# Transposed activations by transfers, float32 gate sums from three bf16 parts, and a new placement of all stages

## What was changed

- `xt`: the eight TensorE transposes per tile through a PSUM bank, and ScalarE's copy from that bank into `hT` (stage `hT`), are replaced by one transposing transfer per tile from SyncE's queue, `hb` to `hT`. `hb` still has one buffer. Its next writers, VectorE's `hb` of the next tile and ScalarE's `xsq` of the next block (which uses it as a dump), wait for the transfer to land; so do the projections and `ab`.
- `tiny`: the four float32 matmuls per block (cumulative sums of the gate and the block's sum) become twelve bf16 matmuls. GpSimd first splits the gate into three bf16 parts, each the rounded rest of the parts before it (new stage `gsp`, four small operations, each behind the other). The masks are stored in bf16 as well.
- All slots and ranks are given anew, also the order of projections, the edges and the weight loads.

```diff
@@ tables (of about 40 lines)
-HEAD = {"block": [-0.25, 0, 0], "token": [-8.25, -8.25, 0], "tile": [0, 0, 0, 0, 0]}
+HEAD = {"block": [4, 0.75, 0], "token": [-14.75, -5, 0.75], "tile": [0.5, 0, 0, 0, 0]}
...
-TOKENS = {"xsq": (-7.5, 0.5, 7), "hb": (13, 3.75, 8), "xt": (15.75, 3.25, 7), "hT": (16.25, 5.75, 2),
...
-          "xrs": (5, 20.25, 1), "ab": (25.25, 23.25, 5), "abe": (27.75, 18, 0), "gexp": (29.25, 8.25, 6),
-          "gg": (29.5, 1.25, 0), "tiny": (28.75, 2.5, 2), "egx": (30, 5.5, 3)}
+TOKENS = {"xsq": (-5, 0.5, 1), "hb": (10, 5.75, 4), "xt": (6.25, 6.75, 6), "cm": (37.5, 3.5, 7),
...
+          "tiny": (29.75, 4.75, 4), "gsp": (28.5, 4.25, 7), "egx": (32.25, 0.25, 3)}
@@ SyncE
+                elif st == "xt":
+                    w.wait_ge(s["hb"], first_tile(b) + x + 1)
+                    if b >= 2:
+                        w.wait_ge(s["ring"], used(b - 2))
+                    e.dma_start_transpose(out=hT[b % 2][:, :, x * 128:(x + 1) * 128], in_=hb[:]).then_inc(s["d_hT"], 16)
@@ TensorE
-                if st == "xt":
-                    w.wait_ge(s["hb"], first_tile(b) + x + 1)
-                    out = bank(st, b, x)[:].bitcast(BF16)
-                    for k in range(8):
-                        ins = e.transpose(out=out[:, k * 128:(k + 1) * 128], in_=hb[:, k * 128:(k + 1) * 128],
-                                          identity=ident[:])
-                    ins.then_inc(s["ring"], 1)
...
-                    w.wait_ge(s["hT"], first_tile(b) + ntile(b))
+                    w.wait_ge(s["d_hT"], 16 * (first_tile(b) + ntile(b)))
...
+                    def sums(where, lhsT, rhs):
+                        for k in range(3):
+                            ins = e.matmul(where, lhsT=lhsT(k), rhs=rhs(k), start=k == 0, stop=k == 2)
+                        return ins
+                    part = lambda k: gp[:, k, 0:n]
+                    sums(out[:, 0:n], lambda k: mi, part)
+                    sums(out[:, n:2 * n], lambda k: sl, part)
+                    ins = sums(out[0:n, 32:160], part, lambda k: mi)
...
-                    e.matmul(out[:, 0:n], lhsT=mi, rhs=g, start=True, stop=True)
-                    e.matmul(out[:, n:2 * n], lhsT=sl, rhs=g, start=True, stop=True)
-                    e.matmul(out[0:n, 32:160], lhsT=g, rhs=mi, start=True, stop=True)
-                    e.matmul(out[:, 2 * n:24], lhsT=cs(C_ONE, 1).to_broadcast([128, 128]), rhs=gseg[:] if b == 0 else g, start=True,
-                             stop=True).then_inc(s["ring"], 1)
...
+                        ins = sums(out[:, 2 * n:24], lambda k: ones_bf[:, 0:1].to_broadcast([128, 128]), part)
@@ ScalarE
-                    if b:
-                        w.wait_ge(s["ring"], taken("xt", b - 1, ntile(b - 1) - 1))
+                    w.wait_ge(s["d_hT"], 16 * first_tile(b))
...
-                elif st == "hT":
-                    w.wait_ge(s["ring"], taken("xt", b, x))
-                    e.copy(out=hT[b % 2][:, :, x * 128:(x + 1) * 128],
-                           in_=bank("xt", b, x)[:].bitcast(BF16).rearrange("p (k i) -> p k i", k=8)).then_inc(s["hT"], 1)
@@ VectorE
-                    if x:
-                        w.wait_ge(s["ring"], taken("xt", b, x - 1))
+                    w.wait_ge(s["d_hT"], 16 * (first_tile(b) + x))
@@ GpSimd
+                elif st == "gsp":
...
+                    e.tensor_copy(out=gp[:, 0, 0:n], in_=g).then_inc(s["gp"], 1)
+                    w.wait_ge(s["gp"], 3 * b + 1)
+                    e.tensor_tensor(out=gr[:, 0:n], in0=g, in1=gp[:, 0, 0:n], op=ALU.subtract).then_inc(s["gr"], 1)
+                    w.wait_ge(s["gr"], b + 1)
+                    e.tensor_copy(out=gp[:, 1, 0:n], in_=gr[:, 0:n]).then_inc(s["gp"], 1)
+                    w.wait_ge(s["gp"], 3 * b + 2)
+                    e.tensor_tensor(out=gp[:, 2, 0:n], in0=gr[:, 0:n], in1=gp[:, 1, 0:n], op=ALU.subtract).then_inc(s["gp"], 1)
```

More of the change, by code:

```diff
@@ L17 @@
 NLEV = 6
[L21 to L24, removed]
+C_PMS, C_SMS, C_ONE, C_SEG = 0, 128, 256, 257
+C_KEEP = 261
+C_ID, C_PNG, C_SNG, C_PMI, C_PSL, C_SMI, C_SSL = range(261, 261 + 7 * 128, 128)
+C_TOT = 261 + 7 * 128
 P_LN, P_GN, P_CA, P_CQ, P_AL, P_DT = 0, 8, 9, 21, 69, 73
@@ L34, in make_consts @@
     c[:, C_ONE] = 1.0
-    for base, neg, segsz in ((C_PMI, C_PNG, 128), (C_SMI, C_SNG, 32)):
+    for mi, ms, sl, neg, segsz in ((C_PMI, C_PMS, C_PSL, C_PNG, 128), (C_SMI, C_SMS, C_SSL, C_SNG, 32)):
         same = (idx[:, None] // segsz) == (idx[None, :] // segsz)
         incl = (idx[None, :] >= idx[:, None]) & same
-        c[:, base:base + 128] = incl
-        c[:, base + 128:base + 256] = (idx[None, :] > idx[:, None]) & same
-        c[:, base + 256:base + 384] = (idx[:, None] > idx[None, :]) & same
+        c[:, mi:mi + 128] = incl
+        c[:, ms:ms + 128] = (idx[None, :] > idx[:, None]) & same
+        c[:, sl:sl + 128] = (idx[:, None] > idx[None, :]) & same
         c[:, neg:neg + 128] = np.where(incl, 0.0, -1e30)
@@ L51 @@
 LOAD = {
-        "wc": [-97.15, -91.6, -81.65, -67.45, -32.25, -23.35, -16.6, -16.5, -13.7, -11.75, -2.75, 0.75, 1.1, 1.45, 2.9, 5.1, 6.3, 11.8, 12.4, 12.95, 13.15, 13.75, 14, 16.75, 18.05, 21.2, 24.85, 25.4, 26.75, 28.75, 29.85, 30.4, 35.45, 36.05, 39.35, 49.65, 57.55, 58.35, 59.05, 63]}
-FIRST = {"s0": (44.5, 6), "sbs": (65.25, 3), "s3x": (81.5, 5), "osx": (83.75, 0), "so": (84.75, 0)}
-HEAD = {"block": [-0.25, 0, 0], "token": [-8.25, -8.25, 0], "tile": [0, 0, 0, 0, 0]}
-TAIL = {"block": [0, -0.25], "token": [0, 0], "tile": [0, -0.25, -0.25, -0.25, 0]}
-PAIRS = {"q": [0, 3, 4.25, 10, 17.75, 21], "g": [6.5, 8.5], "z": [5.75, 13.25], "c": [23.5, 27.75],
-         "x": [26.25, 32.25], "b": [31.25, 47]}
+        "wc": [-91.9, -88.85, -83.2, -78.15, -53.9, -47.85, -44.3, -44.15, -40.75, -40.45, -39.65, -36.45, -23.6, -16.15, -7.7, -2.6, 3.35, 3.4, 5.35, 9.7, 9.9, 11.2, 11.2, 11.8, 12, 23, 24.1, 26.55, 32.8, 33.75, 34.2, 34.4, 44.65, 48, 50.65, 51.05, 51.6, 53.35, 57.05, 66.3]}
+FIRST = {"s0": (63.5, 2), "sbs": (69.75, 3), "s3x": (80.5, 5), "osx": (83.5, 8), "so": (88.75, 8)}
+HEAD = {"block": [4, 0.75, 0], "token": [-14.75, -5, 0.75], "tile": [0.5, 0, 0, 0, 0]}
+TAIL = {"block": [-0.25, -0.25], "token": [0.5, -0.25], "tile": [-0.25, -0.25, -0.25, -0.25, -0.5]}
+PAIRS = {"q": [-0.25, 3.25, 4.25, 9.5, 18.25, 20.25], "g": [4.75, 10.75], "z": [5.75, 13.75], "c": [23.5, 28],
+         "x": [26.75, 31.25], "b": [29.75, 44.75]}
 CHUNK = {"q": [20, 22, 24, 26, 16, 18], "g": [28, 30], "z": [12, 14], "c": [4, 6], "x": [8, 10], "b": [0, 2]}
@@ L66 @@
 NSTG = 5
-TOKENS = {"xsq": (-7.5, 0.5, 7), "hb": (13, 3.75, 8), "xt": (15.75, 3.25, 7), "hT": (16.25, 5.75, 2),
-          "cm": (35.25, 5.5, 3), "dexp": (43, 2, 5), "ctw": (28.25, 1, 1), "cbl": (33.5, 0.75, 6),
-          "xrs": (5, 20.25, 1), "ab": (25.25, 23.25, 5), "abe": (27.75, 18, 0), "gexp": (29.25, 8.25, 6),
-          "gg": (29.5, 1.25, 0), "tiny": (28.75, 2.5, 2), "egx": (30, 5.5, 3)}
[L72 to L76, removed]
@@ L78 @@
-START = 47
[L79 to L101, removed]
+TOKENS = {"xsq": (-5, 0.5, 1), "hb": (10, 5.75, 4), "xt": (6.25, 6.75, 6), "cm": (37.5, 3.5, 7),
+          "dexp": (43.5, 3, 3), "ctw": (25.75, 23, 2), "cbl": (31.25, 7.5, 0), "xrs": (0.75, 14.75, 6),
+          "ab": (25.25, 15, 1), "abe": (27, 26.75, 7), "gexp": (28.75, 0, 0), "gg": (29, 24.75, 0),
+          "tiny": (29.75, 4.75, 4), "gsp": (28.5, 4.25, 7), "egx": (32.25, 0.25, 3)}
@@ new lines @@
+SINGLE = ("xrs", "gsp", "ab", "abe", "gexp", "gg", "tiny", "egx", "ctw", "cbl")
+AFTER = {"mm1": (0, 9), "ev": (2, 5), "hin": (-0.5, 6), "hout": (2, 3), "tap": (2.75, 2), "conv0": (4.25, 5),
+         "conv1": (4.5, 4), "silu": (8.25, 6), "xtap": (1, 1), "xconv": (3.5, 7), "mixa": (8.5, 7), "uh": (53.75, 7),
+         "tq": (80.5, 0)}
+START = 47
+INVERSE = {"qsq": (-2.1, 7), "kv": (-2.4, 1), "ksq": (-1, 7), "nrm": (0.55, 2), "gtn": (1.9, 0), "kk": (-7, 6),
+           "gts": (5.3, 4), "kd": (4.35, 0), "vs": (4.45, 1), "q0": (4.45, 1), "kq": (9.95, 0), "t0": (6.95, 2),
+           "q0t": (8.2, 4), "p0": (8.85, 6), "attn": (13.4, 8), "fa": (11.8, 7), "mg": (24.1, 1), "mge": (25.45, 7),
+           "mx": (26.15, 5), "mxe": (27.5, 1)}
@@ new lines @@
+INVERSE1 = {"qsq": (-1.5, 4), "kv": (0.05, 1), "ksq": (1.9, 2), "nrm": (2.55, 4), "gtn": (2.9, 6), "kk": (0.4, 4),
+            "gts": (3.75, 6), "kd": (4.1, 3), "vs": (4.6, 1), "q0": (6.3, 1), "kq": (11.6, 7), "t0": (8.55, 2),
+            "q0t": (9.15, 2), "p0": (10.6, 2), "attn": (10.7, 1), "fa": (8.65, 6), "mg": (24, 4), "mge": (23.35, 6),
+            "mx": (25.05, 7), "mxe": (25.95, 6)}
+LEVEL = {"lv": (11, 12.25, 15, 18.25, 20.25, 21), "lve": (12.75, 14.5, 17.75, 20.75, 21.5, 21.75)}
+LEVEL1 = {"lv": (10.25, 12.5, 13.5, 14.5, 19, 22.5), "lve": (11, 12.75, 15.5, 17, 19.75, 21.5)}
@@ new lines @@
+RECUR = {"s1k": (24.45, 7), "r": (25.1, 4), "s1q": (31.75, 4), "ov": (31.95, 3), "s2": (29.9, 0), "z": (31, 3),
```

(72 more changed lines are left out.)

## The computation

```python
h = rmsnorm(x, ln_pre)                       # (B, T, 1024)
proj = jnp.einsum('btd,dp->btp', h, w_in)    # contraction over the 1024 features
b_a, c_a, x_a, z_a, qkv, z_g, a_dec, b_beta = jnp.split(proj, splits, axis=-1)
...
g = -jnp.exp(a_log) * jax.nn.softplus(a_dec + dt_bias)      # float32 gate, 4 heads
...
gb = jnp.cumsum(blocks(g), axis=-1)          # sums of the gate inside a block
diff = gb[..., :, None] - gb[..., None, :]
decay = jnp.where(incl, jnp.exp(jnp.where(incl, diff, 0.0)), 0.0)
```

## Baseline

| what | value |
| --- | --- |
| time, median of 3 runs | 1924.11 us (1803.35 to 1968.78) |
| profiled execution, its time | 1803.88 us |
| span of its slowest core | 1802.3 us |
| cores, span and granted TensorE clock | 1791.6 to 1802.3 us, 0.972 to 0.980 |
| PE busy | 1684.6 us (93%) |
| DVE busy | 1602.9 us (89%) |
| ACT busy | 1290.1 us (72%) |
| POOL busy | 950.6 us (53%) |
| 16 DMA engines, DMA from SyncE and ScalarE queues | 19.5% of the span |
| 16 DMA engines, DMA from GpSimd | 11.5% of the span |

### One profiled run, no edit

The page is one execution under the profiler, slowest core; times in us unless marked ns, Lnnn a source line. Parts: engine busy times, 40 slices in busy tenths (PEclk is TensorE's granted clock), DMA queues, the critical chain, the costliest instruction groups (busy, mean ns, idle before and its releaser), DMA issues.

```text
span 1802.3 us, 67118 instructions; the slowest of 8 cores (1791.6 to 1802.3 us)
## 1 busy us (share of the span) xinstructions
PE 1684.6 (93%) x22268; PEld 1323.5 (73%) x22268; DVE 1602.9 (89%) x3891; ACT 1290.1 (72%) x3012; POOL 950.6 (53%) x1485
## 2 busy tenths in 40 slices
PE   1689999999999999999999999999999999999983
PEld 1567777777787777777877787778777777787761
DVE  3689999999999999999999999999999899999972
ACT  2557777777777777777777777777777777787641
POOL 1144566555555665555556555555566565555551
PEclk9789999999999999999999999999999999999986
DMA  8832223332332233323222333232223322322122
GB/s 266 254 113 72 49 72 84 84 73 72 84 73 56 66 84 84 72 72 84 72 61 67 84 84 73 72 84 72 58 64 84 84 72 72 84 73 60 38 59 67
DMA packets 46091, 148.73 MB, mean 83 GB/s; under 512 B 5428, under 2 KB 11192, under 8 KB 45752
## 3 DMA queue, kind: packets, MB, share of 16 engines
q1 hardware_dynamic: 36392, 110.35, 19.5%
q0 software_dynamic: 9360, 34.08, 11.5%
HBM read 108.50 MB, written 35.92 MB: 80 GB/s over the span
## 4 chain that ended last, share of the span: by engine, by line
PE 61%; ACT 12%; issue 10%; DVE 9%; DMA 4%; POOL 1%; ACTq 1%; SPq 0%; DVEq 0%; POOLq 0%
PE ps_pP L587 33%; PE ps_pT L779 6%; PE ps_pO L779 4%; ACT sb_GTi L830 4%; PE ps_pL L668 3%; ACT sb_pq L890 2%; PE ps_pT L683 2%; DVE sb_accq L991 2%; PE ps_pP L578 2%; DVE sb_hb L953 2%; ACT sb_accq L849 2%; ACT L872 2%; PE ps_pL L673 1%; PE ps_pS L731 1%; DVE sb_vs L1053 1%
## 5 line engine op out<-in xcount | busy, mean ns | idle before, releaser
L587 PE MATMUL ps_pP<-sb_hT,sb_w_in_bf 128*128 128x256 bf16 (+1 forms) x8448 | 999.8, 274 | 27.4 <-ACT sb_pre L839 12.7
L587 PEld LDWEIGHTS ps_pP<-sb_hT,sb_w_in_bf 128*128 128x128 bf16 x8448 | 798.9, 99 | 127.2 <-issue 33.7
L991 DVE SCALAR_TENSOR_TENSOR sb_accq<-sb_pre,sb_prm,sb_accq 128x256 f32<-128x256 f32 (+1 forms) x1188 | 527.6, 507 | 34.5 <-ACT sb_accq L849 32.4
L890 ACT CAST sb_pq<-ps_pL 128x512 bf16<-128x512 f32 (+1 forms) x325 | 179.2, 551 | 44.3 <-PE ps_pL L673 43.5
L839 ACT COPY sb_pre<-ps_pP 128x512 f32<-128x512 f32 (+1 forms) x198 | 117.6, 594 | 102.3 <-PE ps_pP L587 101.6
L849 ACT ACTIVATE sb_accq<-sb_pre,sb_prm 128x256 f32<-128x256 f32 (+1 forms) x396 | 182.3, 521 | 6.2 <-ACT sb_pre L839 0.4
L1290 POOL TENSOR_TENSOR sb_rstd<-sb_va,sb_pw 128x1 f32<-128x1 f32 x65 | 35.8, 550 | 233.8 <-DVE sb_va L1128 233.8
L1282 POOL TENSOR_TENSOR sb_ff<-sb_fb,sb_pw 128x4 f32<-128x4 f32 x65 | 71.7, 1103 | 156.1 <-DVE sb_fb L1116 156.1
L1242 POOL TENSOR_TENSOR sb_qsq<-sb_qkvT 128x512 bf16<-128x512 bf16 x65 | 67.7, 1042 | 136.9 <-ACT sb_qkvT L856 136.9
L856 ACT ACTIVATE sb_qkvT<-sb_accq 128x512 bf16<-128x512 f32 (+1 forms) x198 | 126.1, 637 | 7.3 <-DVE sb_accq L991 4.5
L796 ACT ACTIVATE sb_hb<-sb_xt 128x1024 bf16<-128x1024 f32 x65 | 68.7, 1057 | 63.1 <-DMA sb_xt<-xp 57.6
(11 more groups left out here) (190 smaller groups left out, 3558.3 us busy)
## 6 DMA issues: line engine op xcount, KB each, us to landing
sb_xt<-xp SPq DMA_DIRECT2D x32, 1024.0 KB, 7.7
sb_xres<-xp POOLq DMA_DIRECT2D x64, 512.0 KB, 6.1
yp<-sb_xres SPq DMA_DIRECT2D x64, 512.0 KB, 3.0
sb_cb<-rows SPq DMA_DIRECT2D x32, 512.0 KB, 4.2
sb_xres<-w_in SPq DMA_DIRECT2D x14, 512.0 KB, 8.3
sb_yt<-w_in SPq DMA_DIRECT2D x6, 512.0 KB, 8.1
sb_stA<-w_in SPq DMA_DIRECT2D x6, 512.0 KB, 8.3
sb_stB<-w_in SPq DMA_DIRECT2D x6, 512.0 KB, 7.1
```

The source lines that it names most:

```text
L587: ins = e.matmul(bank(kind, b, k)[:, hf * nt(b):(hf + 1) * nt(b)], lhsT=w_in_bf[:, kk, c * 128:(c + 1) * 128], rhs=hT[b % 2][:, kk, 0:nt(b ...
L890: e.copy(out=pq[x % 2][:, 0:n].rearrange("p k h i -> p (k h i)"), in_=pL[:, 0:256 * n]).then_inc(s["lqe"], 1)
L991: e.scalar_tensor_tensor(out=av[:, c], in0=pv[:, c, :, j:j + ln], scalar=cqw_t[:, c0 + c, j:j + 1], in1=av[:, c], op0=ALU.mult, op1=ALU.ad ...
```

## Timing with the edit

The changed kernel took 1816.92 us (median of 5 runs), the kernel before 1803.35 us beside it.

What follows compares the result with a forecast made beforehand. TensorE was taken as the limit; 64 to 76 us off it, about 2 to 2.3 us a block, would leave it level with VectorE, so about 50 us gained from 1803.88 us: 1752 us, range 1712 to 1815 us.

Steps and rivals of the forecast that it cites:

- TensorE sets the pace before: Steady stretch of the kernel before: TensorE is the limit, busy 1501.35 of 1520 us, with VectorE close behind at 1417.83.
- 64 to 76 us off TensorE: Transposes of hb (41.0 or about 29 us) and float32 gate sums (49.8 us) go, bf16 matmuls (15 us) come in.
- the forecast 15 us: Gate sums on TensorE: twelve bf16 matmuls cost about 0.45 us in each of 33 blocks, 15 us in all.
- Transfers land within the 7 us between the two writes of `hb`: Single hb buffer: its two writes lie 5.75 slots, some 7 us, apart, and a transfer was taken to land within that.
- The single buffer: Strongest way to a slower kernel: with 10 us transfers VectorE stands about 3 us a block, 96 us, for about 1850 us.
- The time of a block, about 47 us: Steady stretch before: a block of 256 tokens takes about 47 us, with some 46.4 us of TensorE and 43.8 of VectorE.
- Neither engine at 99%, and about 50 us gained: After the change VectorE (43.8 us a block) stands level with TensorE (44.2), so neither reaches 99% and about 50 us come.
- Nothing leaves VectorE: VectorE's work per block: the change takes nothing off it, so it stays at 43.8 us a block.
- GpSimd's four small operations have room: The gate split on GpSimd: its four small operations were said to have room; no cost was given.
- ScalarE is not the limit: ScalarE loses its copies into hT, which was to help the order, but it isn't the limit; no size given.

## Review

### Why the prediction was wrong

The main cause: the change took 1.5 us of work a block off TensorE, and VectorE became the limit at once. It had far less room than expected, and the new placement used up more than that room. It set convolution instructions of VectorE beside GpSimd products that hold them up, so that VectorE was busy 48.9 us in a block and no longer 47.9. The proof that the limit moved is a pair of runs. With the last tap of half of the q/k/v convolution left out, six VectorE instructions of 0.39 us less per block, the kernel before stayed as it was (ratio 0.9991) and the changed one gained 50 us (1817 to 1767 us).

Point by point:

- **TensorE sets the pace before: right.** It was busy 98.7% of the middle of the run, and less VectorE work left the time where it was.
- **64 to 76 us off TensorE: a little too much.** Its busy time fell by 60.9 us. The transposes and float32 sums were 90.8 us, as read; the bf16 sums that replace them cost 28.1 us and not the forecast 15 us.
- **Transfers land within the 7 us between the two writes of `hb`: right.** They took 3.1 us, and VectorE did not wait for them in the steady stretch. The single buffer was no danger there.
- **The time of a block, about 47 us: wrong.** I divided the stretch by 32 blocks, and it holds only 29.6. The true figure was 51.4 us, with 50.8 us of TensorE and 47.9 us of VectorE. This scaled both engines alike and did not by itself spoil the forecast.
- **Neither engine at 99%, and about 50 us gained: the first step that failed.** By its own figures this let VectorE be busy 43.8 of some 45.5 us, 96%. VectorE was busy 94 to 95% where it set the pace: in the changed kernel 48.9 of 51.7 us, and 48.0 of 50.7 us in a run with GpSimd's squares of q replaced by a fill that reads nothing. The other 2.8 us of a block are waits of at most 1.2 us, for TensorE and in dependent chains, and gaps between instructions. VectorE's 47.9 us from before plus these 2.8 us make 50.7 us a block; against 51.4 us that is 0.7 us, an estimate made after the fact of 22 us over 32 blocks, and not 50. The run with the fill, in which VectorE had 48.0 us of work, ended 14 us under the kernel before.
- **"Nothing leaves VectorE", and nothing was to be added: the second step that failed.** The 1.0 us that came to a block is an estimated 32 us over 32 blocks, about as much as the first step was off, and enough to turn 22 us of gain into a loss of 10; measured were 14. The convolution instructions that ran beside GpSimd's 128x512 products took 0.95 to 1.65 us and not 0.48 us, and there were 92 of them and not 60; the group cost 40.2 us more, with 22.3 us given back by the scaling into `hb`. That such collisions cost time nearly one for one is seen in the run with the fill: it took 33.8 us off that group and 30 us off the time.
- **GpSimd's four small operations have room: right by its busy time, but their wait was put at nothing.** In the middle 1000 us of the changed kernel TensorE waited 11.3 us for them, 0.6 us a block. The time fell by 30 us in the run with the fill while this wait stayed (12.3 us), so it wasn't what set the pace there. With the new operations in the order of the kernel before (1827 us) TensorE waited 18.5 us in 1000 for them, its largest wait, and 75.8 us in a first try with the split behind two longer GpSimd operations, which took 1988 us.
- **ScalarE is not the limit: right, and for another reason than given.** Its lost copies (65.5 us) came back as table loads (82 us). Taking these loads away again brought nothing (1825 against 1817 us).
- **The changed operations or the new placement?** Not separated in full. The added long convolution instructions come from the placement: with the operations in the order of the kernel before there were 59. But there the time was 1827 us, with a block at 51.3 us, TensorE's waits for the split, and 21 us lost at the start. A placement that avoids both, an earlier turn for VectorE's emptying of the bank, and each of the two changed operations alone were not run. Of the 12 us by which the profiled span grew, 8.6 us lie between the first and the last tile's output, 3.3 us ahead of them.

On the long instructions the Trainium skill ("SBUF — State Buffer", section "Who interferes with whom") says that a VectorE instruction with two SBUF inputs contends with a GpSimd instruction that reads SBUF, not with one that only writes it. The same page of the Trainium skill (section "Summary: rules for kernel authors") says that the second one to issue is blocked until the first finishes. The traces agree for the 128x512 products: the long instructions ended 0.3 us behind the end of the product, most of them had begun 0.2 to 0.5 us behind its start, and a third of them went when one such product became a fill that reads nothing. They don't agree in two places. In the changed kernel 93 convolution instructions that began during a GpSimd product of only 128x4 elements, which reads SBUF for 1.1 us by its span, stayed at 0.48 us. And beside the squares of the changed kernel the long instruction had mostly begun 0.1 us ahead of the squares, during a small GpSimd copy, and was held up even so; spans on GpSimd are rough.

### What to carry to other kernels

When the busiest engine is relieved, work out the room up to the second engine from the level at which that engine really runs when it leads, its dependent chains and gaps included; 93% busy beside a leader at 99% may leave next to nothing. A pair of runs settles who leads: take the same few instructions off the second engine in the old and the new kernel. And after a new placement compare mean with median duration of every large VectorE group: a mean that grew at an unchanged median is a reason to look in the timeline for GpSimd operations beside the long ones, and here it counted nearly in full once VectorE led (33.8 us of the group, 30 us of the time).

### What the runs showed of the hardware

- A two-input VectorE instruction of 0.48 us took 0.95 to 1.65 us beside a GpSimd product of 128x512 elements read from SBUF. It stayed at 0.48 us beside GpSimd operations on 4 or 6 columns. A GpSimd fill of the same tile did not lengthen it at the places where the squares had done it.
- The scaling into `hb` (128x1024, one SBUF tensor input) took 1.45 us and not 0.75 us in the 30 cases in which it began during a GpSimd product of 128x512 elements.
- A transposing transfer of 128x1024 bf16 from SBUF to SBUF landed 3.1 us after its issue, while loads and stores ran beside it. The 65 of them brought 68,640 more packets on the queue (36,392 to 105,032) and raised its share of the DMA engines from 19.5% to 24.3%. Loads of 1024 KB of input landed no later than before (6.3 us, before 7.7 us), those of 512 KB into `sb_cb` somewhat later (5.0 us, before 4.2 us).
- TensorE's granted clock was 0.95 of full speed on average in the middle of the run in which TensorE waited 4 us in every block, and 1.00 in all others. It fell from 2.4 to 1.2 GHz once a block, behind such a wait: one wait's 5 us had 1.00, the 4 us after it 0.57. That run took 171 us more than the changed kernel. The waits for the split were 134.8 us in all, and TensorE's own busy time was 51.6 us a block, against 49.6 us with the same operations and the short waits.
